# Scaling expert outputs in their slots, adding two experts by one-hot products, and gathering the rest earlier

## What was changed

Gates are brought into slot order by a one-hot product (`slot_gate`), and every expert's result is multiplied by its slot's gate as it leaves PSUM. Only experts 0 to 13 are stored in `y_rows`, which has one more row of zeros; a token's slot in expert 14 or 15 is clamped to that row. GpSimd gathers into ring buffers that experts 14 and 15 no longer need, as soon as expert 13's rows are stored and expert 15's gate product is done. The results of experts 14 and 15 stay in SBUF as a high and a low part; TensorE multiplies them by the one-hot `picks` and sums both experts per token tile in PSUM, and VectorE adds that to `x`. In layer 0 the high part of layer 1's first weights goes to the ring and is made earlier, and the loads of its second and third column chunk are issued later. The order of VectorE's norms and splits at the layer boundary also changes.

```diff
+GATHERED = NE - 2
+ZERO_ROW = GATHERED * P
...
-        y_rows = scratch("y_rows", [NE * P, D])
+        y_rows = scratch("y_rows", [ZERO_ROW + 1, D])
...
+        picks = [rounded(first_hi[:, 512 * i:512 * i + 512]).rearrange("p (t n) -> p t n", t=TT) for i in range(2)]
+        SUM_BANK = (0, 4, 2, 6)
...
+        def y_got(layer, t, a):
+            at = chunk_base(layer) + ODD_PLACE[GATE] if a else 6 - chunk_base(layer) + 2 * UP
+            return ring[:, at:at + 2, :].rearrange("p a (t n) -> p (a t) n", n=D)[:, t, :]
+        def y_part(i, part):
+            return down_hi[:, i, part * D:(part + 1) * D]
...
@@ SP: loads of layer 1's first three chunks
-                    for s in range(3):
-                        load(1, s, qkv_use(1, s, 0), cols(qkv_w[1], s), KD)
+                    load(1, 0, qkv_use(1, 0, 0), cols(qkv_w[1], 0), KD)
...
+                if layer == 0:
+                    sp.wait_ge(early_added, TT)
+                    load(1, 1, qkv_use(1, 1, 0), cols(qkv_w[1], 1), KD)
+                    sp.wait_ge(chunk_done[0], qkv_use(1, 0, 0))
+                    load(1, 2, qkv_use(1, 2, 0), cols(qkv_w[1], 2), KD)
@@ GpSimd
                 pool.wait_ge(slots_ready, layer + 1)
-                pool.wait_ge(y_written, 16 * NE * (layer + 1) + 16)
+                pool.wait_ge(unit_used, nth(GATE, NE - 1) + (UNITS * layer + 2))
+                pool.wait_ge(y_written, 16 * GATHERED * (layer + 1) + 16)
                 for t in range(TT):
                     for a in range(2):
-                        pool.indirect_dma_start(y_got_of[layer][:, t, a, :], None, y_rows,
+                        pool.indirect_dma_start(y_got(layer, t, a), None, y_rows,
...
@@ ScalarE
                     for n in range(2):
-                        act.activation(y_sb[:, n * CH:(n + 1) * CH], bank(2 + n), ACT.Copy).then_inc(y_copied, 1)
+                        act.activation(y_sb[:, n * CH:(n + 1) * CH], bank(2 + n), ACT.Copy,
+                                       scale=slot_gate[:, bass.ds(e, 1)]).then_inc(y_copied, 1)
...
+                def y_high(i, at):
+                    e = GATHERED + i
+                    act.wait_ge(unit_used, nth(DOWN, e) + (done + 2))
+                    for n in range(2):
+                        act.activation(rounded(y_part(i, 0)[:, n * CH:(n + 1) * CH]), bank(at + n), ACT.Copy,
+                                       scale=slot_gate[:, e:e + 1]).then_inc(y_copied, 1)
...
-                results(NE - 2)
-                act.wait_ge(unit_used, done + UNITS)
-                act.activation(y_last[:, 0:CH], bank(4), ACT.Copy).then_inc(y_copied, 2)
...
-                act.dma_start(y_rows[(NE - 1) * P:NE * P], y_last).then_inc(y_written, 16)
+                y_high(0, 2)
+                if layer == 0:
+                    w_high(1, 0, 0)
+                    w_high(1, 0, 1)
+                y_high(1, 6)
@@ VectorE, before expert 0 (the gates were computed after the slots)
+                for a in range(2):
+                    dve.tensor_tensor(gate_hot[a], e_hot[a], bc(gate[:, a], NE), ALU.mult).then_inc(hits_ready, 1)
                 unit_low(UP, 0, 0, 0)
+                xT_lower(0)
                 unit_low(UP, 0, 0, 1)
-                xT_lower(0)
+                full(7)
+                dve.tensor_copy(slot_gate, bank(7, NE)).then_inc(slot_gate_ready, 1)
...
                 expert(0, 0, first=True)
+                for i in range(2):
+                    dve.tensor_tensor(picks[i], iota.unsqueeze(1).to_broadcast([P, TT, P]), bc(tok_from[:, i], P),
+                                      ALU.is_equal).then_inc(hits_ready, 1)
@@ VectorE, after expert 15
+                def early_add(t):
+                    dve.wait_ge(y_loaded[t], 32 * (layer + 1))
+                    link(dve.tensor_tensor(x[:, t, :], x[:, t, :], y_got(layer, t, 0), ALU.add))
+                    dve.tensor_tensor(x[:, t, :], x[:, t, :], y_got(layer, t, 1), ALU.add).then_inc(early_added, 1)
...
+                early_add(0)
+                early_add(1)
+                y_low(0, 2)
+                early_add(2)
+                y_low(1, 6)
+                early_add(3)
...
+                def last_add(t):
+                    dve.wait_ge(sums_full, TT * layer + t + 1)
+                    dve.wait_ge(early_added, TT * layer + t + 1)
+                    dve.tensor_tensor(x[:, t, :].rearrange("p (n c) -> p n c", n=2), psum[:, SUM_BANK[t]:SUM_BANK[t] + 2, :],
+                                      x[:, t, :].rearrange("p (n c) -> p n c", n=2), ALU.add).then_inc(x_done, 1)
+                last_add(0)
+                last_add(1)
                 if layer == 0:
                     w_low(1, 0, 0)
+                    norm(2, 0)
+                last_add(2)
+                if layer == 0:
+                    hT_low(1, 0)
+                    norm(2, 1)
+                last_add(3)
...
-                for t in range(TT):
-                    dve.wait_ge(y_loaded[t], 32 * (layer + 1))
-                    link(dve.scalar_tensor_tensor(x[:, t, :], y_got_of[layer][:, t, 0, :], gate[:, 0, t:t + 1], x[:, t, :],
-                                                  ALU.mult, ALU.add))
...
@@ TensorE
+                pe.wait_ge(hits_ready, 6 * layer + 4)
+                fill(7, counted=False)
+                for a in range(2):
+                    for t in range(TT):
+                        ins = pe.matmul(bank(7, NE), hits[a][:, t, :].bitcast(F32), gate_hot[a][:, t, :],
+                                        start=a == 0 and t == 0, stop=a == 1 and t == TT - 1)
...
+                def add_up(i, t):
+                    pe.wait_ge(y_split, 4 * layer + 2 * i + 2)
+                    for part in range(2):
+                        for n in range(2):
+                            ins = pe.matmul(bank(SUM_BANK[t] + n), picks[i][:, t, :], rounded(y_part(i, part)[:, n * CH:(n + 1) * CH]),
+                                            start=i == 0 and part == 0, stop=i == 1 and part == 1)
+                    if i == 1:
+                        ins.then_inc(sums_full, 1)
+                pe.wait_ge(hits_ready, 6 * layer + 6)
+                for t in range(3):
+                    add_up(0, t)
+                for t in range(3):
+                    add_up(1, t)
+                add_up(0, 3)
+                add_up(1, 3)
```

More of the change, by code:

```diff
@@ L36 @@
 EPS = 1e-6
-N_PARAM = 16
+N_PARAM = 17
 HIGHEST = 3e38
@@ L283, in build @@
         beyond = cut(2, TT)
+        slot_gate = cut(NE)
+        tok_last, tok_from = cut(2), cut(2, TT)
+        gate_hot = [e_logit, chosen]
         def view(name):
@@ L315, in build @@
         hits = [hits_all[:, a] for a in range(2)]
-        y_last = xg
+        hits_over = [rounded(first_hi[:, 1024 + 512 * a:1536 + 512 * a]).rearrange("p (t n) -> p t n", t=TT) for a in range(2)]
+        picks = [rounded(first_hi[:, 512 * i:512 * i + 512]).rearrange("p (t n) -> p t n", t=TT) for i in range(2)]
+        SUM_BANK = (0, 4, 2, 6)
         rsum_rows = first_hi[:, 0:SEQ]
@@ L335, in spent_ring @@
             return ring[:, a:a + 6, :].rearrange("p a n -> p (a n)")
-        y_got_of = [spent_ring(layer)[:, 0:8 * D].rearrange("p (t a n) -> p t a n", t=TT, a=2) for layer in range(2)]
+        over_got_of = [spent_ring(layer)[:, 0:8 * D].rearrange("p (t a n) -> p t a n", t=TT, a=2) for layer in range(2)]
         w_over_of = [spent_ring(layer).rearrange("p (s n) -> p s n", s=3) for layer in range(2)]
@@ L470, in w_hi_of @@
         def w_hi_of(layer, c, b):
+            if layer == 1 and c == 0:
+                return ring[:, 10 + b, :]
             return early_w(layer) if c == 6 and b == 0 else w_hi[:, b]
@@ L497, in load @@
                 for b in halves:
-                    if layer and use == per_layer[s] + 1:
-                        sp.wait_ge(unit_used, nth(s, NE - 2) + b + 1)
+                    if layer and s == 0 and use == per_layer[s] + 1:
+                        sp.wait_ge(unit_used, nth(GATE, NE - 2) + b + 1)
                     sp.dma_start(half_chunk(layer, s, b).rearrange("p (k n) -> p k n", k=k // 2),
@@ L612, in _ @@
                 if layer == 0:
-                    for s in range(3):
-                        load(1, s, qkv_use(1, s, 0), cols(qkv_w[1], s), KD)
+                    load(1, 0, qkv_use(1, 0, 0), cols(qkv_w[1], 0), KD)
                 with sp.If(fullest(sp, layer) > P):
                     sp.wait_ge(unit_used, UNITS * (layer + 1))
+                    sp.wait_ge(early_added, TT * (layer + 1))
                     with sp.Fori(0, NE) as e:
@@ L749, in _ @@
                     gather(i + 1)
+                pool.wait_ge(slots_ready, layer + 1)
+                pool.wait_ge(unit_used, nth(GATE, NE - 1) + (UNITS * layer + 2))
[3 more added lines that the diff above has]
+                        pool.indirect_dma_start(y_got(layer, t, a), None, y_rows,
+                                                bass.IndirectOffsetOnAxis(ap=slot_of[:, a * TT + t:a * TT + t + 1], axis=0),
```

(100 more changed lines are left out.)

31 lines of the change are left out of this document (12 added, 19 removed).

## What the kernel has to compute

```python
gate = jax.nn.softmax(e_l, axis=-1) * g_p             # two gates per token
expert = g_idx * EXPERTS_PER_GROUP + e_idx            # two experts per token
...
xs = xt[slot_tok].reshape(n_blocks, MOE_BLOCK, d)     # rows gathered by expert

def expert_block(args):
    xb, e = args
    hid = jax.nn.silu(xb @ w_gate[e]) * (xb @ w_up[e])
    return hid @ w_down[e]

ys = lax.map(expert_block, (xs, block_expert)).reshape(cap, d)
y = jnp.zeros_like(xt).at[slot_tok].add(ys * slot_w[:, None].astype(ys.dtype))
...
x = x + y
```

## The kernel as it stood

| | |
|---|---|
| median of 3 runs | 1292.49 us |
| profiled execution, time / span | 1290.71 / 1288.9 us |
| TensorE busy | 1153.5 us (89%) |
| VectorE / ScalarE / GpSimd busy | 852.5 / 735.9 / 239.7 us |
| chain that ended last | PE 82%, DVE 7%, issue 4%, ACT 3%, DMA 3%, POOL 1% |
| TensorE busy, 612 to 640 us (end of layer 0) | 4.28 us of 28, granted clock 0.58 |
| TensorE busy, 1262 to 1289 us (end of layer 1) | 0 us of 27 |

### One profiled run, no edit

How to read it: one execution, slowest core, us unless ns; L and a number is a source line. 1 busy time by engine, 2 the same in 40 slices (tenths; PEclk the granted TensorE clock), 3 DMA queues, 4 the chain that set the end, 5 groups by cost and what they waited for, 6 DMA issues and landing times.

```text
span 1288.9 us, 16854 instructions
## 1 busy us (share of the span) xinstructions
PE 1153.5 (89%) x5788; PEld 928.6 (72%) x5788; DVE 852.5 (66%) x1021; ACT 735.9 (57%) x937; POOL 239.7 (19%) x227
## 2 busy tenths in 40 slices
PE   5999999895999999999299997888967999999991
PEld 4878766584778888888288885556866788888881
DVE  4333266535698998886633317988446998888983
ACT  4433366525487788785334325666253878787760
POOL 3503564001111110010500161222011111001102
PEclk9999999896899999999599998999968999999996
DMA  9532232174799999999421320000836999999956
GB/s 307 162 132 94 92 104 72 67 264 153 251 353 397 391 394 387 390 387 332 164 82 66 131 94 28 31 29 3 323 132 215 347 395 391 392 386 382 388 199 229
DMA packets 131571, 294.32 MB, mean 228 GB/s; under 512 B 14408, under 2 KB 20696, under 8 KB 131520
## 3 DMA queue, kind: packets, MB, share of 16 engines
q1 hardware_dynamic: 113552, 253.57, 54.7%
q10 hardware_dynamic: 10928, 22.73, 4.6%
q0 software_dynamic: 7040, 17.34, 4.1%
HBM read 278.37 MB, written 23.62 MB: 234 GB/s over the span
## 4 chain that ended last, share of the span: by engine, by line
PE 82%; DVE 7%; issue 4%; ACT 3%; DMA 3%; POOL 1%; SPq 0%; DVEq 0%; POOLq 0%; ACTq 0%
PE psum L1666 27%; PE psum L1984 27%; PE psum L2009 13%; PE psum L1969 2%; PE psum L1787 2%; PE psum L1686 1%; DVE h L1355 1%; PE psum L1759 1%; PE psum L1771 1%; PE psum L1992 1%; PE psum L1867 1%; PE psum L1640 1%; POOL ring L779 1%; PE psum L1693 1%; PE psum L1851 1%
## 5 line engine op out<-in xcount | busy, mean ns | idle before, releaser
L1984 PE MATMUL psum<-ring_rounded,work_rounded 128*128 128x512 f32 x512 | 201.3, 393 | 0.0
L1666 PE MATMUL psum<-work_rounded,hT_rounded 128*128 128x512 f32 x480 | 189.9, 396 | 1.8 <-DVE ring_rounded L1181 1.8
L1666 PE MATMUL psum<-work_rounded,h_rounded 128*128 128x512 f32 x448 | 176.3, 393 | 0.0
L1666 PE MATMUL psum<-ring_rounded,hT_rounded 128*128 128x512 f32 x416 | 163.7, 394 | 0.0
L2009 PE MATMUL psum<-down_hi_rounded,work_rounded 128*128 128x512 f32 x480 | 156.1, 396 | 0.0
L1429 DVE TENSOR_TENSOR ring_rounded<-ring,down_hi_rounded 128x2048 fp32r<-128x2048 f32 x60 | 134.8, 2289 | 31.1 <-ACT down_hi_rounded L1059 31.1
L1181 DVE TENSOR_TENSOR ring_rounded<-ring,work_rounded 128x2048 fp32r<-128x2048 f32 x30 | 68.9, 2299 | 123.4 <-ACT work_rounded L821 123.4
L1429 DVE TENSOR_TENSOR ring_rounded<-ring,h_rounded 128x2048 fp32r<-128x2048 f32 x64 | 143.8, 2289 | 0.7 <-ACT h_rounded L1059 0.7
L1429 DVE TENSOR_TENSOR ring_rounded<-ring,hT_rounded 128x2048 fp32r<-128x2048 f32 x64 | 143.8, 2286 | 0.0
L1059 ACT ACTIVATE h_rounded<-ring 128x2048 fp32r<-128x2048 f32 x64 | 119.1, 1917 | 3.6 <-DMA h_rows<-h 3.6
L821 ACT ACTIVATE work_rounded<-ring 128x2048 fp32r<-128x2048 f32 x30 | 57.3, 1915 | 107.6 <-PE psum L1666 103.5
(11 more groups left out here) (195 smaller groups left out, 2063.0 us busy)
## 6 DMA issues: line engine op xcount, KB each, us to landing
ring<-in_moe_w_gate SPq DMA_DIRECT2D x64, 1024.0 KB, 10.6
ring<-in_moe_w_up SPq DMA_DIRECT2D x64, 1024.0 KB, 12.8
ring<-in_moe_w_down SPq DMA_DIRECT2D x64, 1024.0 KB, 12.7
y_rows<-work ACTq DMA_DIRECT2D x32, 512.0 KB, 6.9
ring<-in_na_w_qkv SPq DMA_DIRECT2D x12, 1024.0 KB, 9.8
ring<-in_diff_w_qkv SPq DMA_DIRECT2D x12, 1024.0 KB, 7.9
ring<-in_na_w_o SPq DMA_DIRECT2D x4, 1024.0 KB, 6.3
h_rows<-h ACTq DMA_DIRECT2D x8, 512.0 KB, 4.9
```

Source lines behind the costliest of these rows:

```text
L1666: ins = pe.matmul(bank(b0 + t), rounded(l), rounded(r[:, k, :]), start=b == 0 and k == 0 and n == 0, stop=b == 1 and k == 3 and n == 2)
L1984: ins = pe.matmul(bank(to), rounded(l[:, k, :]), rounded(r), start=k == 0 and n == 0, stop=k == KD - 1 and n == 2)
```

## On the chip

The kernel now needs 0.97% less time.

The changed kernel takes 1280.7 us (median of 6 runs, 1274.63 to 1282.31) against 1292.56 us before (6 runs): a ratio of 0.9903, 95% interval 0.9881 to 0.9925. It is faster by 11.9 us, where 22 us were forecast. The profiled execution took 1278.03 us, with a span of 1276.2 us.

What follows compares the result with a forecast made beforehand. TensorE is busy through all experts, so time is lost at the two layer ends, where it stands still. Sum: 1292.5 - 13 (layer 1) - 11.5 (layer 0) + 2.6 (added work) = 1270.6; expected 1270.5 us, range 1265 to 1278.

Steps and rivals of the forecast that it cites:

- the same steps: End of layer 0: scaling, splitting and adds as in layer 1 finish two token tiles near 620 us; 11 to 12 us saved.
- this slowing: Gathers under expert 15 are issued a little slower because VectorE is busy; one issue took 2.94 us beside VectorE's splits.
- the last pair: Layer 1, under expert 15: the last pair of gathered rows lands near 1264 us.
- Layer 1's end: After layer 1's last down product: 14 to 15 us remain in place of 27, so 13 us saved.
- the last early add: Layer 1, after the last product: 2.5 us for VectorE's one remaining early add.
- four adds: Layer 1's end: four VectorE adds at about 1.28 us each, with the one-hot products hidden under them.
- The price of the new work before and during expert 0: Around expert 0: gates move into VectorE's wait for gathered rows; picks hold TensorE up about 1.3 us per layer.
- The strongest danger: Both layer ends: gathers under expert 15 take over twice as long, VectorE splits late, 1297 us; chance of slower 0.02.

Runs made afterwards that it cites:

- its second profile: Profile of a repeat of the changed kernel with nothing edited, on the same chip as the run with the store alone; measured 1279.56 us, ratio 0.9908.

## Afterwards

### Why the prediction was wrong

**The cause of the gain was right.** The kernel is faster because the gathers run under expert 15. With the gathers held back until the last product and all else kept, the kernel took 1301.95 us, against 1280.7 us with them early and 1291.5 us before the change. The one-hot products, the scaling and the new order earn nothing by themselves: without the overlap they cost 10 us.

**The size was wrong, 11.9 us instead of 22, and most of it at one place: the end of layer 0.** The prediction let "the same steps" as in layer 1 finish the first two token tiles near 620 us, 7.5 us after the last product, and start the first projection near 629 us, and counted 11.5 us. The tiles were finished at 626.2 us, 12.6 us after the last product, the projection started at 636.4 us, and the stretch from the last product to the dense projection fell from 36.9 to 31.8 us, by 5.1 us. The step that failed is that all early adds but one would be done before the last product's result. VectorE got the second tile's rows only at 613.64 us, as the last product ended, and then had 7.3 us of early adds, 2.8 us of splits and 2.35 us of last adds in a row. With the gathers left out and every add kept, two tiles were finished 7.7 us after the last product, as forecast: the late rows are 4.9 us of the 6.4 us that were missed. Another 1.2 us lie between the finished tiles and the projection, where 9 us were counted and 10.2 were needed; there GpSimd's first step of the norm took 2.10 us, as it was held by a split of weights on VectorE.

**Why the rows were late.** Two causes, of which only the first was taken out by itself. First, the store of expert 13's rows took 7.65 us in layer 0, beside weight loads, where it took 4.83 us in layer 1. With layer 1's first weights loaded only after that store it took 4.68 us, and two tiles were finished 10.7 us after the last product instead of 12.6. The forecast let the store be as fast in layer 0 as in layer 1. Second, GpSimd's issue of a gather takes 0.99 us beside an idle VectorE, and up to 2.93 us when it meets a split on VectorE, as it ends 0.87 us after that split: from the first issue to the second tile's first add it was 12.6 us in layer 0 and 13.9 us in layer 1, and 10.0 us with the gathers moved behind the last product. The prediction had named this slowing, but only to place the last pair. No run takes the splits away from the gathers and keeps the rest, so the second cause's share of the end of layer 0 is not measured.

**Layer 1's end was right in kind, 2 us off in size.** The prediction counted 3 us after the last product to scale and split expert 15's result, 2.5 us for the last early add, 5.1 us for four adds and 4 us for the store. The last pair of rows was there in time (forecast near 1264 us; its adds began without a wait at 1265.65), but VectorE was not: three tiles of adds stood behind the second pair here too, not one, and so the last early add began 5.9 us after the last product and not 3 us. The other terms took 2.4, 4.6 and 3.5 us. The stretch is 16.4 us where 14 to 15 were counted, and it fell by 10.9 us instead of 13. Without the early adds, but with every wait kept, the two ends took 28.4 and 14.1 us; without the gathers 26.2 and 13.4 us. So the supply of rows costs more at both ends than the work of adding them.

**The price of the new work before and during expert 0 was nearly right.** Forecast were 1.3 us per layer for the picks and nothing for the gates. TensorE's longest wait for VectorE in expert 0 rose from 1.4 to 2.6 us in each layer: the picks, 1.29 us of VectorE, cost 1.2 us. The gates' one-hot product takes 3.6 us of TensorE at half clock, and most of it was hidden in the wait for the gathered rows: from the product that lists the rows to the first transposes it was 9.3 us in both layers, where it was 8.6 and 8.5 us before, and later in expert 0 only 0.2 and 0.5 us of this were left. That is 1.4 and 1.7 us per layer. The two stretches that hold it grew by 1.3 and 2.0 us, but between two profiles of the same kernel they also moved by 2.1 and 1.0 us.

**The strongest danger occurred in part.** Gathers that take over twice as long, with VectorE splitting late behind them, were to make the kernel slower at 1297 us (the kernel before with the 2.6 us of added work is 1295.1 us). VectorE did wait for the rows in order and split late, but the second pair took only 1.3 to 1.4 times as long as with the gathers behind the last product. The rows of zeros show no price of their own: from the fourth issue to the second tile's first add it was 5.6 to 5.9 us, and 6.1 us with the gathers behind the last product.

What stays open: the profiled execution shows 12.7 us less in the span, the medians 11.9 us. The order of splits and adds (1273.67 us with the splits first) moved the median by 7 us, of which the layer ends show 1.7 us and 32 router products at a higher clock 3.1 us; the rest does not show in the two profiled executions, and no run says what decides where the lower clock falls.

### What to carry to other kernels

Work moved ahead of a bottleneck's end counts only from when its data land. So trace its own supply chain at each place where it stands: the store before it, what is loaded beside that store, the issue, and the order of the engine that consumes it. A sum made at one layer's end need not hold at the other. An engine that runs its queue in order behind late data piles up everything it could have done before. Gathers issued by GpSimd beside a busy VectorE are to be priced by the VectorE instruction that they meet: here an issue ended 0.87 us after it, up to three times the undisturbed 0.99 us.

### What was not expected of the hardware

The time of untouched stretches moves with where the halved clock falls. The last 32 router products of layer 1 lie in the chain of waits of the changed kernel as

```profile
942.86 6.66 PE psum L1768 x32
```

and in that of the kernel with the splits first as

```profile
940.52 3.53 PE psum L1768 x32
```

for the same instructions, with a granted clock of 0.50 from 942.9 to 949.5 us in the first and 0.98 from 940.5 to 944 us in the second. These 3.1 us are as much as the two kernels differ in the third stretch. The same 32 products of layer 0 took 4.36 us in the changed kernel and 6.86 us in its second profile. From 280 to 320 us the granted clock was 0.77 in the changed kernel and 0.71 in its second profile, a mix of the two levels (1.0 is 2.4 GHz, 0.5 is 1.2 GHz) in a stretch where TensorE waits for the router's small steps; the last product of layer 0 came 2.1 us later in the second. One kernel's six runs spread over 7.7 us, those with the lower mean clock being longer (0.970 for the shortest, 0.960 for the longest). A difference of some microseconds between medians is therefore to be looked up in the stretch that was changed.

A norm's tiny operation on GpSimd is held like the gathers. In the changed kernel it took 2.10 us and ended at 628.46 us, 0.05 us after the split of weights (626.13 to 628.41 us) that ran on VectorE beside it,

```profile
626.36 2.10 POOL L668 TENSOR_SCALAR small<-small 128x1 f32<-128x1 f32 x1 [12.08 <-ACT h L861]
```

In the kernel before the same operation took 0.43 us where it began late in an add of VectorE's (631.06 to 632.34 us) and 0.19 us where it met none:

```profile
631.96 0.43 POOL L641 TENSOR_SCALAR small<-small 128x1 f32<-128x1 f32 x1
...
638.15 0.19 POOL L641 TENSOR_SCALAR small<-small 128x1 f32<-128x1 f32 x1 [2.18 <-ACT h L830]
```

It too ended 0.05 us after the instruction that it met (632.39 against 632.34). What such an operation costs is set by how much of VectorE's instruction is left when it starts.
